# Reordering TensorE's filler work in a hybrid attention and expert layer

**Profiler page.** How to read it: one execution, slowest core, us unless ns; L and a number is a source line. 1 busy time by engine, 2 the same in 40 slices (tenths; PEclk the granted TensorE clock), 3 DMA queues, 4 the chain that set the end, 5 groups by cost and what they waited for, 6 DMA issues and landing times.

```text
span 948.6 us, 16277 instructions
## 1 busy us (share of the span) xinstructions
PE 905.6 (95%) x6187; PEld 598.8 (63%) x6187; DVE 587.0 (62%) x1746; ACT 243.4 (26%) x637; POOL 217.4 (23%) x302
## 2 busy tenths in 40 slices
PE   5999899999999999999999999889899999999995
PEld 5687687696596787768769756565444444444442
DVE  2367876786785786687677578768334423535443
ACT  1343321431432332342242134222111101111110
POOL 7020020020020001002002000300444644465653
PEclk9999999999999999999999999999999999999998
DMA  8920101010010020110100104604459768889621
GB/s 312 394 108 1 45 23 45 17 53 23 24 67 22 25 68 1 46 46 23 46 24 1 45 2 164 258 23 156 168 183 333 275 196 285 295 310 349 195 89 59
DMA packets 50472, 113.81 MB, mean 120 GB/s; under 512 B 11207, under 2 KB 12487, under 8 KB 50384
## 3 DMA queue, kind: packets, MB, share of 16 engines
q1 hardware_dynamic: 34064, 87.07, 25.6%
q0 software_dynamic: 14592, 25.22, 7.8%
q10 hardware_dynamic: 1728, 0.31, 0.2%
HBM read 112.54 MB, written 25.17 MB: 145 GB/s over the span
## 4 chain that ended last, share of the span: by engine, by line
PE 87%; DVE 9%; issue 1%; DMA 1%; ACT 1%; POOL 0%; POOLq 0%; ACTq 0%; DVEq 0%
PE pm L429 79%; PE pm L432 7%; DVE pqkv L1486 2%; PE pm L833 1%; DMA qkvT<-h_mid,w_sb 0%; DVE xT L1309 0%; DMA xt<-in_x 0%; DVE bs L1730 0%; DVE xT L1422 0%; ACT pqkv L1027 0%; DVE X L1668 0%; DVE sc L1654 0%; DVE aTm L1681 0%; DVE pT L1551 0%; DVE hT L1438 0%
## 5 line engine op out<-in xcount | busy, mean ns | idle before, releaser
L429 PEld LDWEIGHTS pm<-hT,w_sb 128*128 128x128 f32 x1544 | 176.3, 194 | 5.9 <-DVE hT L1438 3.0
L429 PE MATMUL pm<-hT,w_sb 128*128 128x128 f32 x1544 | 177.5, 277 | 2.3 <-DVE hT L1438 2.3
L429 PE MATMUL pm<-w_sb,hT 128*128 128x512 f32 (+1 forms) x384 | 153.6, 542 | 0.0
L2022 POOL TENSOR_TENSOR tail<-tail,rows 128x512 f32<-128x512 f32 x8 | 10.8, 1346 | 485.6 <-ACT aTm L1048 485.6
L429 PE MATMUL pm<-wo_sb,pT 128*128 128x512 f32 x256 | 115.4, 597 | 2.7 <-ACT pT L1099 1.4
L429 PE MATMUL pm<-w_sb,ctmp 128*128 128x512 f32 (+1 forms) x264 | 102.8, 599 | 0.6 <-DVE ctmp L1820 0.6
L429 PEld LDWEIGHTS pm<-w_sb,hT 128*128 128x128 f32 x384 | 70.0, 193 | 51.6 <-issue 45.9
L1486 DVE SCALAR_TENSOR_TENSOR pqkv<-ci,cw,pqkv 128x128 f32<-128x128 f32 x288 | 77.4, 344 | 15.7 <-ACT pqkv L1027 15.6
L429 PEld LDWEIGHTS pm<-wo_sb,pT 128*128 128x128 f32 x256 | 46.6, 190 | 52.8 <-issue 48.8
L1886 DVE TENSOR_TENSOR ci<-pm,gain 128x512 f32<-128x512 f32 x32 | 20.6, 686 | 94.4 <-PE pm L833 51.9
L429 PEld LDWEIGHTS pm<-w_sb,ctmp 128*128 128x128 f32 (+1 forms) x264 | 39.9, 175 | 52.9 <-issue 52.2
(11 more groups left out here) (345 smaller groups left out, 1474.0 us busy)
## 6 DMA issues: line engine op xcount, KB each, us to landing
w_sb<-in_w_gate_up SPq DMA_DIRECT2D x12, 2048.0 KB, 14.6
w_sb<-in_w_down SPq DMA_DIRECT2D x12, 1024.0 KB, 5.8
wo_sb<-in_w_gate_up SPq DMA_DIRECT2D x4, 2048.0 KB, 14.6
w_sb<-in_w_in SPq DMA_DIRECT2D x3, 2048.0 KB, 20.5
xt<-in_x SPq DMA_DIRECT2D x8, 512.0 KB, 4.6
xT<-in_x_turned SPq DMA_DIRECT2D x8, 512.0 KB, 3.6
w_sb<-in_w_in SPq DMA_DIRECT2D x4, 1024.0 KB, 12.9
wo_sb<-in_w_out SPq DMA_DIRECT2D x1, 4096.0 KB, 22.3
```

Source lines behind the costliest of these rows:

```text
L429: return pe.matmul(o_, lhsT=l_, rhs=r_, start=start, stop=stop, skip_group_check=True)
L2022: g.tensor_tensor(qk_in[:, 0:QH, :], qk_in[:, 0:QH, :], gqk[:, None, 0:DH].broadcast_to([P, QH, DH]), ALU.mult)
```

**Old kernel.**

| | before |
|---|---|
| median of 3 runs | 951.06 us (950.38 to 951.93) |
| the profiled execution: time, span | 950.38 us, 948.6 us |
| TensorE (PE) busy | 905.6 us, 95% |
| VectorE (DVE) busy | 587.0 us, 62% |
| ScalarE (ACT) busy | 243.4 us, 26% |
| share of TensorE in the chain that ended last | 87% |
| granted TensorE clock, mean | 0.99 |

**Reference program.**

```python
# per chunk and head (gated delta rule)
a_kk  = where(strict, (k * beta) @ k.T * decay, 0)
t_inv = triangular_solve(eye + a_kk, eye)
u, w  = t_inv @ (v * beta), t_inv @ (k * beta * exp(g))
# then, chunk after chunk
v_new = u - w @ s
o     = q @ s + qk @ v_new
s     = s * d + k.T @ v_new
...
x = x + concat(y_a, y_b) @ w_out          # y_b: sliding-window attention
tok = rms_norm(x) * gain                   # router: tok @ [w_group, w_expert]
for e in range(16):
    gu  = tok @ w_gate_up[e]               # 1024 x 512
    act = silu(gu[:, :256]) * gu[:, 256:]
    y   = y + gates[:, e] * (act @ w_down[e])
```

**Modification.** Four pieces of work move within TensorE's queue; none is added or left out, and no other engine's program changes. In the level loop, `mm(pm[3]...)` is a level's first product and `mm(pm[2]...)` its second. The router product `logits(pv)` moves from behind the second product of level 0 to the place ahead of the Y wait; the last two steps of `ahead(3, ...)` and the first two of `ahead(4, ...)` move likewise at levels 1 and 3; `sum_logits` goes ahead of its neighbour. In the expert loop `turn_glu(i)`, the transposes of the gated product, moves ahead of the second half of the down product of expert i - 1.

```diff
                         if nx is not None:
                             keys_by_state()
+                            if pv is not None:
+                                logits(pv)
...
+                    if l == 1 and nx is not None and pv is not None:
+                        sum_logits(pv)
...
                     if l == 1:
-                        ahead(3, range(0, 2))
-                        if nx is not None and pv is not None:
-                            sum_logits(pv)
+                        ahead(3, range(0, 4))
...
                     elif l == 3:
                         ahead(3, range(4, KD))
+                        ahead(4, range(0, 2))
...
-                    if l == 0 and nx is not None and pv is not None:
-                        logits(pv)
-                    elif l == 1:
-                        ahead(3, range(2, 4))
-                    elif l == 3:
-                        ahead(4, range(0, 2))
                     if l == 2:
...
                     turn_rows(i + 1)
+                turn_glu(i)
                 if i:
                     down(i - 1, 1)
                     down_half(i - 1, 0)
-                turn_glu(i)
                 combine(i)
```

**After the run.** Run time went up by 1.8%.

| | before | after |
|---|---|---|
| median of 4 runs | 951.01 us (950.38 to 951.93) | 967.91 us (966.69 to 969.48) |
| ratio, 95% interval | | 1.0178 [1.0158, 1.0198] |
| the profiled execution: time, span | 950.38 us, 948.6 us | 969.91 us, 968.1 us |
| TensorE (PE) busy | 905.6 us, 95% | 905.7 us, 94% |
| VectorE (DVE) busy | 587.0 us, 62% | 587.5 us, 61% |

TensorE's busy time hardly moved (905.6 and 905.7 us), so what was added is idle time between its instructions.

The account below looks back on a forecast made before the run. The prediction took TensorE, busy 95% of the span, to bound the kernel. It summed 951.1 + 11.4 + 12.1 - 0.7 = 973.9 us, took off one or two level-3 stalls and forecast 973.0 us, range 967 to 976.

Parts of the forecast that it names:

- That TensorE bounds the kernel, so only its uncovered waits count: Whole kernel: TensorE is busy 95% of the span, so what counts is whether each product finds its input ready.
- That nothing comes back from the extra cover of ScalarE's copies of Y: Level loop, middle tiles: the Y copies that gain cover have no wait there, so no time is won back.
- That an uncovered X update costs 0.60 us, 19 times, 11.4 us in all: Levels 0 and 3 in tiles 1 to 6, level 1 in tiles 0 to 6: 19 x 0.60 = 11.4 us added.
- That nine experts have empty halves and stall 1.34 us, 12.1 us in all: Experts 1 to 14: in nine with empty extra half slots, TensorE stalls 1.34 us for the gated product, 12.1 us.
- That the last expert gives 0.7 us back, as the earlier turn uses its idle time: Last expert: the earlier turn can use idle time of 0.75 and 0.35 us, about 0.7 us back.
- The sum: Whole kernel: 951.1 + 11.4 + 12.1 - 0.7 = 973.9 us, less one or two level-3 stalls; forecast 973.0 us.
- one or two stalls: Level 3 of the level loop: one or two stalls taken off, because in tile 6 VectorE may be late anyway.

**Why the prediction was right, and where it missed.**

The main cause: TensorE runs its queue in order, and the change takes independent work from the places where it had covered a step of VectorE, so TensorE now waits for that step. In the level loop, the six doubling steps that build the inverse X in each tile of 128 tokens, this is the update of X behind a level's second product; in the experts it is the gated product, whose turn (its transposes) now stands ahead of a down product. TensorE's busy time stays at 905.6 and 905.7 us while the median goes from 951.01 to 967.91 us. With only the turn in the experts moved the kernel took 960.15 us, and with only the pieces in the level loop moved 957.62 us, against 949.51 us for the kernel before in the same session: 10.6 and 8.1 us. As soon as enough work stood behind VectorE's input again, the price was gone: with the turn put behind that down product the kernel took 948.95 us, and with one of the two moved projection steps left in its old place at levels 1 and 3 (nothing else changed) 949.93 us.

- *That TensorE bounds the kernel, so only its uncovered waits count:* right. TensorE's waits for X went from 6.9 to 16.8 us, and its waits for the gated product from none to eight of 1.16 or 1.17 us; together that is some 19 us more, beside the 19.5 us between the two traces.

- *That nothing comes back from the extra cover of ScalarE's copies of Y (a level's first product, which its second needs):* right. No wait for Y in the middle tiles existed to be removed; the two waits for Y in the last tile, 1.0 us, are the same after.

- *That an uncovered X update costs 0.60 us, 19 times, 11.4 us in all:* the mechanism was right, the term too large. The trace has 18 such new waits of 0.52 to 0.53 us: six at level 0, seven at level 1, five at level 3 (in tile 6 VectorE was late anyway, as the prediction had allowed for). From start to start each does cost 0.60 us, but a tile pays less than three times that: from one middle tile to the same place in the next the kernel took 465.73 - 389.08 = 76.65 us before and 472.79 - 394.68 = 78.11 us after, 1.46 us more instead of 1.80. The prediction had counted the moved steps at the same length as before. Joined to their neighbours they ran shorter: at level 3 of tile 1 the six steps took 3.63 + 1.92 = 5.55 us in two blocks before, and 5.35 us in one block after; at level 1, 3.73 us in two and 3.61 us in one. The level loop as a whole grew by 8.76 us between the two traces.

- *That nine experts have empty halves and stall 1.34 us, 12.1 us in all:* the count was wrong, and the term too large. Eight of the experts 1 to 14 wait; the ninth was expert 1, whose first half is filled. A turn does start 1.33 us later than it could in such an expert, 1.17 us of it shown as idle, but two neighbouring experts grew by only 1.22 and 1.07 us (14.54 to 15.76 and 12.89 to 13.96 us from one expert's gate and up products to the next's). With only the turn moved the experts' stretch grew by 9.54 us.

- *That the last expert gives 0.7 us back, as the earlier turn uses its idle time:* wrong. The earlier turn ran in the idle time, but the last down product then waited 0.78 us for VectorE's addition of the expert before, where it had waited 0.35 us for ScalarE's copy. From its gate and up products to the end the last expert took 16.85 us before and 16.80 us after. So the idle time was held by two chains, ScalarE's copy (done at 934.85 before) and VectorE's addition (done at 934.75), and the change shortened one.

- *The sum:* 11.4 + 12.1 - 0.7 was forecast, less one or two stalls; the stretches of the two traces give 8.76 + 10.30, of which 0.70 us is one wait put down to issue that the trace with only the turn moved does not have. Both large terms came out too large, so the median landed 5.1 us under the 973.0 us forecast and only just inside the range. Part of the gap between traces (19.5 us) and medians (16.9 us) goes with TensorE's clock: the kernel after took 968.83, 969.48 and, profiled, 969.91 us at a mean granted clock of 0.990, and 967.00 and 966.69 us at 0.992 and 0.991.

The Trainium skill ("Perfetto Trace Analysis", Optimization Strategy) has the reader find the gaps of the bounding engine and the instruction that releases each; the waits for X, 6.9 us before and 16.8 us after, are that reading here.

**What to carry to other kernels.**

In a queue that runs in order, filler belongs behind the instruction that starts another engine's work and ahead of the one that needs its result; moved one place earlier, it no longer covers that hand-over. The cover need only be as long as the part of the hand-over that is left when TensorE gets there: here 0.60 us for X and 1.33 us for the gated product. One projection step (1.05 us from start to start) or one down product (1.88 us) was enough, and a second step added nothing measurable. Before counting such stalls, count the cases in which a branch skips the work that would have covered them.

**What the runs showed of the hardware beyond that.**

Work of one kind ran a little faster in one block than in two with small products between: 5.35 us against 5.55 us for the same six projection steps.

After VectorE's late X update in tile 6 the granted clock of TensorE fell in some executions and not in others. The rows are the busy time of each engine in the stretch behind that wait, with TensorE's clock in the column ahead of the last two: first the kernel before (1.79 us of wait), then the kernel with only the pieces in the level loop moved (2.00 us of wait).

```profile
563.20:571.00 7.80, 7.74 (x29) 3.42 (x30) 4.48 (x19) 1.43 (x3) 0.00 (x0) 0.78 0.00 1
```

```profile
572.00:578.00 6.00, 5.98 (x29) 2.76 (x29) 4.47 (x18) 1.43 (x3) 0.00 (x0) 1.00 0.00 1
```

The mean of 0.78 lies between the full 2.4 GHz and the half, 1.2 GHz. The same six projection steps took 7.11 us in the first stretch and 5.42 us in the second, so an execution with this fall is about 1.7 us longer; the trace of the full change has it too, with 0.80. So the two traces compared for the sum above both have it. The level stretch of the kernel with only the level loop's pieces moved, 586.26 - 81.08 = 505.18 us, is 1.75 us shorter than the 506.93 us with the full change, which is about the price of the fall. Whole runs differ with their clock too: of the 20 runs of the kernel before in the second session, the nine with a mean granted clock of 0.990 took 949.84 to 951.78 us and the six with 0.993 took 946.42 to 948.35 us. The Trainium skill ("TensorE: Matmul & The Clock Gate", What's actually happening) says that idle time throttles this clock to 1.2 GHz and activity releases it to 2.4 GHz. The fall after a wait agrees; why it comes in one execution and not in another, no run here shows.
